# A planned TensorE order that holds on to score tiles and prices the turns to and from them

## The edit

The planned size of a score tile falls from 0.34 to 0.23 us. When the operation before on TensorE was a score tile, the next score tile's rank counts 12 lower in the choice among those that can begin within 0.1 us of the earliest. And 0.11 us is added to the planned end of an operation on TensorE whenever it is a score tile and the one before it was not, or the other way round. The instructions of an operation are not touched; the order and the PSUM banks that the plan gives out are what can differ.

```diff
-        sc = self.op("sc", "T", 0.34, 0, (("qn", tiles), ("pv", m + 1 - NE)), take=2, spare=1, after=tiles, **where)
+        sc = self.op("sc", "T", 0.23, 0, (("qn", tiles), ("pv", m + 1 - NE)), take=2, spare=1, after=tiles, **where)
...
                 if could:
                     first = min(b for b, _ in could)
-                    begin, one = min((c for c in could if c[0] <= first + PATIENCE), key=lambda c: c[1].rank)
+                    last = self.on[e][-1].kind if self.on[e] else ""
+                    begin, one = min((c for c in could if c[0] <= first + PATIENCE),
+                                     key=lambda c: c[1].rank - (HOLD if c[1].kind == last == "sc" else 0))
                     if best is None or begin < best[0]:
                         best = (begin, one)
...
             end = begin + one.size
+            if one.engine == "T" and self.on["T"] and (one.kind == "sc") != (self.on["T"][-1].kind == "sc"):
+                end += TURN
...
 PATIENCE = 0.1
+HOLD = 12
+TURN = 0.11
```

## The program it belongs to

```python
B_PATTERNS = ((128, 1), (512, 4), (2048, 16))
h = _rmsnorm(x, norm_g[l])
proj = jnp.einsum('bsd,dn->bsn', h, w_in[l])
...
# _dilated_window, per pattern: each block of n = window // dilation = 128 queries
# sees its own block of keys and the one before it
s = jnp.einsum('bdcqhe,bdckhe->bdchqk', qb, kk).astype(jnp.float32) * (hd ** -0.5)
s = jnp.where(mask[:, None], s, NEG)
e = jnp.exp(s - m)
o = jnp.einsum('bdchqk,bdckhe->bdcqhe', p, vv)
...
merged = jax.nn.sigmoid(g_a) * ya + jax.nn.sigmoid(g_b) * yb
x = x + jnp.einsum('bsd,de->bse', merged, w_out[l])
```

## Where the time went without the edit

| | before |
|---|---|
| median of 3 runs | 989.28 us (988.92 to 989.55) |
| the profiled execution, its time | 989.38 us |
| its span, slowest core (all: 982.0 to 988.3) | 988.3 us |
| TensorE matmul busy (PE) | 920.8 us, 93% |
| TensorE weight load busy (PEld) | 525.6 us, 53% |
| VectorE busy (DVE) | 645.7 us, 65% |
| ScalarE busy (ACT) | 508.8 us, 51% |
| GpSimd busy (POOL) | 141.7 us, 14% |
| score matmuls (L883) | 768, 37.3 us busy, first at 90.6 and last at 596.2 us |

### Its profile

One profiled execution on the slowest core, in us unless ns is written; L12 is line 12 of the kernel. 1 busy time (PEld: TensorE's weight loads), 2 busy tenths in 40 slices (PEclk: granted clock), 3 DMA queues, 4 the chain that ended last, 5 costly groups with the idle time before them and its releaser, 6 DMA issues.

```text
span 988.3 us, 20459 instructions; the slowest of 8 cores (982.0 to 988.3 us)
## 1 busy us (share of the span) xinstructions
PE 920.8 (93%) x7162; PEld 525.6 (53%) x7264; DVE 645.7 (65%) x926; ACT 508.8 (51%) x930; POOL 141.7 (14%) x174
## 2 busy tenths in 40 slices
PE   1659989999999999999999999899999999999898
PEld 1335655675656765666756585454444444444343
DVE  5566897567866578765687687877877633333333
ACT  3557986557766658665576746644333322222100
POOL 1000000000000000000001000103454433433100
PEclk9969999999999999999999999999999999999999
DMA  8935441221311213212216312001122294542187
GB/s 217 246 105 152 109 107 23 44 55 22 66 34 33 55 26 58 48 33 44 44 23 104 63 29 55 1 1 53 33 44 38 33 217 110 111 92 64 47 303 269
DMA packets 34179, 79.33 MB, mean 80 GB/s; under 512 B 3744, under 2 KB 4896, under 8 KB 34080
## 3 DMA queue, kind: packets, MB, share of 16 engines
q0 software_dynamic: 15072, 26.61, 17.4%
q1 hardware_dynamic: 16560, 42.49, 12.9%
q10 hardware_dynamic: 2448, 8.91, 2.9%
HBM read 87.83 MB, written 16.78 MB: 106 GB/s over the span
## 4 chain that ended last, share of the span: by engine, by line
PE 85%; ACT 5%; issue 4%; DVE 3%; DMA 3%; POOL 0%; ACTq 0%; DVEq 0%; SPq 0%; another core or an unknown queue 0%; POOLq 0%
PE pb L853 19%; PE pb L959 14%; PE pb L871 13%; PE pb L945 11%; PE pb L907 8%; PE pb L967 6%; PE pb L898 4%; PE pb L926 4%; PE pb L883 3%; DMA xt<-xo 2%; PE pb L859 2%; DVE hb L1089 1%; ACT junk L988 1%; PE pb L844 1%; PE pb L936 1%
## 5 line engine op out<-in xcount | busy, mean ns | idle before, releaser
L853 PE MATMUL pb<-hTo,wr 128*128 128x512 bf16 x728 | 177.6, 387 | 5.3 <-DVE hTo L1095 1.8
L997 ACT ACTIVATE sq<-pb 128x512 bf16<-128x512 f32 (+1 forms) x120 | 70.1, 584 | 124.5 <-PE pb L853 124.3
L853 PEld LDWEIGHTS pb<-hTo,wr 128*128 128x128 bf16 x768 | 71.7, 99 | 79.7 <-issue 7.5
L1013 ACT ACTIVATE E<-pb 128x512 bf16<-128x512 f32 x192 | 102.9, 591 | 21.7 <-PE pb L883 21.4
L945 PE MATMUL pb<-hTo,wr 128*128 128x512 bf16 x501 | 110.1, 379 | 0.6
L871 PE MATMUL pb<-wr,hTo 128*128 128x128 bf16 x1536 | 107.4, 221 | 0.8 <-ACT E L1013 0.8
L765 POOL DMA_DIRECT2D wr<-w_in x68 | 36.6, 541 | 498.2 <-PE pb L853 281.9
L871 PEld LDWEIGHTS pb<-wr,hTo 128*128 128x128 bf16 x1536 | 97.8, 120 | 5.5 <-issue 1.3
L1104 DVE SCALAR_TENSOR_TENSOR kT<-pb,cf,lr 128x512 bf16<-128x512 f32 (+1 forms) x72 | 70.8, 984 | 40.5 <-ACT lr L1005 39.8
L1003 ACT ACTIVATE lr<-pb,cf 128x512 f32<-128x512 f32 (+1 forms) x120 | 81.1, 676 | 13.4 <-remote 6.7
L1139 DVE TENSOR_TENSOR acc<-pb,acc 128x512 f32<-128x512 f32 x64 | 70.8, 1107 | 25.0 <-PE pb L898 24.8
(11 more groups left out here) (84 smaller groups left out, 1370.9 us busy)
## 6 DMA issues: line engine op xcount, KB each, us to landing
wr<-w_in POOLq DMA_DIRECT2D x68, 256.0 KB, 4.4
xt<-xo SPq DMA_DIRECT2D x16, 512.0 KB, 13.6
gates<-gs SPq DMA_DIRECT2D x32, 256.0 KB, 2.2
xt<-xh SPq DMA_DIRECT2D x16, 512.0 KB, 4.1
gl<-gates SPq DMA_DIRECT2D x32, 256.0 KB, 2.9
xf<-xo ACTq DMA_DIRECT2D x16, 512.0 KB, 5.7
out<-ot SPq DMA_DIRECT2D x16, 512.0 KB, 5.4
Wv<-w_in POOLq DMA_DIRECT2D x2, 1024.0 KB, 15.0
```

The source lines that it names most:

```text
L853: ins = tn.matmul(ps[:, 0:one.n], w[:, kc, :], src[:, kc, one.t0:one.t0 + one.n], start=(kc == 0), stop=(kc == 7))
L1013: sc.activation(self.E[i % NE][:, h].rearrange("p b c q -> p (b c q)"), self.bank[one.src.banks[h][1]][:], AF.Exp, scale=8.0).then_inc(S[" ...
```

## A guess before measuring

The prediction took TensorE to bound the attention part. Joins saving 5 to 8.5 us, less about 0.5 us for delayed sums, took about 6.3 us off 989.3: 983.0 us, range 976.5 to 989.0.

## Timing with the edit

The edit cost 0.67% of the run time.

| | before | after |
|---|---|---|
| median of 4 runs | 989.1 us (988.28 to 989.55) | 995.41 us (995.3 to 996.62) |
| ratio, 95% interval | | 1.0067 (1.005 to 1.0085): slower |
| span of the profiled execution, by core | 982.0 to 988.3 us | 991.9 to 995.3 us |
| runs of score tiles in TensorE's order (96 tiles) | 91 | 52 |

A forecast was written before the change was run, and what follows sets the result against it.

The forecast's parts named there:

- What bounds the stage: TensorE bounds the attention part, busy 97.91 of 100 us from 300 to 400 us; time saved there reaches the end.
- The price of a turn: On TensorE, turning into score tiles costs 0.11 us and out 0.10; each joined tile saves about 0.21 us.
- How many tiles join: Of 96 score tiles in the attention part, 25 to 40 newly join the one before, saving 5 to 8.5 us.
- What the joins cost: Two exponentials back to back keep ScalarE some 2.4 us and delay the sums behind them; about 0.5 us taken off.
- The way to the other side: Paired exponentials free query/key banks late; TensorE stalls some 0.4 us at each of 30 joins: 995 us; chance of slower 0.13.

## Looking back

### Why the prediction was wrong

**The cause.** With the change TensorE saves 8.1 us of turns (the way into a run of score tiles and out of it) and waits 15.9 us longer, most of it for PSUM banks: on one core each, waits that end when a bank is let go rise from 5.0 to 18.8 us, waits for an operand only from 4.6 to 6.4. A joined score tile is computed before ScalarE can read it, and each tile holds its two banks 0.5 us longer (505 instead of 406 us of bank time over the 96 tiles). When the order with all its joins was kept on every engine, and only the sums over a head were put into the bank of their own query or key tile (which spares a bank, and serves only to measure), the time went from 1.0067 to 0.9975 of the kernel before, and the waits for banks from 18.8 to 4.9 us. Without the lower rank for a next score tile the same spare bank was worth 0.44% instead of 0.92% (989.78 to 985.74 us), so about half of that gain belongs to the order that holds on to score tiles.

**What bounds the stage: right, and the reason for the loss.** The prediction had TensorE as the bound of the attention part, with time saved there reaching the end. That holds for time lost as well: the last product with the values ends 7.8 us later (mean of six cores), and the kernel takes 6.3 us more. TensorE was even fuller than the prediction's row said, 99.22 instead of 97.91 us of the 100 from 300 us on, on a core whose trace has all matmul records. An engine with no idle time has none to hide a new wait in.

**The price of a turn: right.** It was read as 0.11 us in and 0.10 out from three places of the trace. Over all turns it is 18.1 us for about 90 runs of score tiles before and 10.1 for about 52 after, 0.20 us for a way in and out both times. The Trainium skill ("TensorEngine Tiling (Array Packing)", Key Properties) says that going from one tiling mode to another drains TensorE. The trace agrees, with 0.20 us a pair of turns.

**How many tiles join: right.** 25 to 40 were expected and 39 came, with 8.1 us saved where 5 to 8.5 were expected.

**What the joins cost: the step that failed.** The prediction took off 0.5 us for exponentials that queue up on ScalarE and delay the sums. The joins cost 15.9 us of waits, 0.41 us each, twice the 0.21 us that a join saves. The prediction used the eight banks only to ask whether a second tile could begin, and did not go on to ask who lacks a bank once it has: a run of two holds four banks, a run of three six. The Trainium skill ("TensorEngine Tiling (Array Packing)", Gotcha 1: PSUM Pressure) says that row tiles write to different banks and so raise the pressure on PSUM. Here a score tile takes two banks for 0.23 us of TensorE's work and held them 2.4 to 2.9 us.

**The way to the other side: right in size, in part by luck.** The prediction also told how the change could lose: paired exponentials make squares and normalisation late, the banks of query and key tiles come free late, and TensorE stalls 0.4 us at each of 30 joins, 12 us lost against 6 gained, 995 us. 995.41 us and 0.41 us a join were measured, but with 39 joins, 15.9 us lost and 8.1 gained: loss and gain were both larger than that, and the two misses nearly cancel. The banks were others, too. By what the waits ended on, it is mostly the scores' own banks (6.9 us) and those of the product with the values (5.4), then the query and key tiles' (3.0) and the sums' (2.2). The prediction gave this side a chance of 0.13.

**What rival explanations are worth.** The new sizes and the price of a turn, without the lower rank for a next score tile, gave 1.001 of the time before, so they are not it. Late squares on ScalarE are real but small: with banks to spare the waits for a square were 6.3 us in the order that holds on to score tiles and 4.3 in the other. All waits for operands were 11.6 and 5.8 us there, and together with what bank waits remained (4.9 and 0.3) they used up the turns saved: 985.95 us with that order and 985.74 without. Joining only where the plan had four banks free saved 4.1 us of turns and cost 4.0 us of waits, and the time did not move.

### What to carry to other kernels

On an engine that is full, grouping work to save switches is worth its saving only if the grouped results can be taken away as fast as they come. Here the saving was not earned even with a bank to spare. Before grouping, multiply the buffers that a group holds by the time until its consumer reads them, and see who needs those buffers next. When a wait appears on the full engine, ask whether the instruction that ended it made an operand or let go a buffer: an instruction whose result the waiting one doesn't read points to the buffer. And a condition at the moment of the join (four banks free) only halved the cost of a join, which was not enough to gain time.

### What the runs showed of the hardware

A matmul that waited for a bank started 0.14 to 0.15 us after the last reader of the bank had ended, on ScalarE and on VectorE alike (292.55 to 292.69 us in the place shown), so each such wait costs that much beside the lateness itself. Products with the values are the exception: the four that waited for a bank in the trace after started 0.25 us after its last reader. The turn between the 64-row and the 128-row matmuls cost about 0.1 us each way, next to a product with the values, a sum or a projection alike.
